# Routing moved into the attention block, and p @ w_ple_proj with it

### Which function is being tuned?

```python
h = h + mixed @ w_out
m = rmsnorm(h, g_ffn)
h = h + hier_moe(m, ...)      # top group of 4, then top 2 of its 8 experts
gate = sigmoid(rmsnorm(h, g_ple) @ w_ple_gate)
h = h + gate * (p @ w_ple_proj)
# in hier_moe
p_grp = softmax(x @ w_rg + b_rg);  g_w, g_id = top_k(p_grp, 1)
e_w, e_id = top_k(softmax(le_of_group), 2)
gates = g_w * e_w / sum(e_w)
expert = g_id * EXPERTS_PER_GROUP + e_id     # rows are gathered into blocks of 128 per expert
y[row] += gate * (silu(xb @ w_gate[e]) * (xb @ w_up[e])) @ w_down[e]
```

### What was edited?

The routing block is gone as a block: its constants, its products and its VectorE chain run at the end of the attention block, in memory laid out so that they don't meet what attention still uses. The picks use fewer operations. Ranks are read from PSUM without a copy. The slot table has 32 columns (each expert's first 128 rows) instead of 48 in two halves; row numbers are split in two bfloat16 terms, and the one-hots are made in bfloat16 by three wide VectorE operations instead of 36 on VectorE and 18 on GpSimd. The slots of overflow blocks are made in the overflow branch, which runs only if there are any. The first two experts' weights, their gathers and the first two splits of weights are issued in the attention block too. The product p @ w_ple_proj is computed there from a transposed p loaded from memory, copied by ScalarE, stored to a buffer in memory, and loaded tile by tile in the last stage, which no longer transposes p or multiplies by w_ple_proj. At the start, the identity's load is counted with the other constants (six instead of five), and its two users wait for all of them.

```diff
-                    pe.wait_ge(s_ident, 16)
+                    pe.wait_ge(s_const, 16 * N_CONST)
@@ attention block, SyncE
+                sp.dma_start(wp_raw[:].rearrange("p k n -> p (k n)"), A["w_ple_proj"]).then_inc(s_wp, 16)
...
+                sp.dma_start(pT_raw[:].rearrange("p k n -> p (k n)"), A["p_T"]).then_inc(s_pt, 16)
+                sp.wait_ge(sc_done, len(units))
+                load_part(sp, slice(0, 1), 0, w_g[0], s_wg[0])
+                load_part(sp, slice(0, 1), 1, w_u[0], s_wu[0])
...
+                sp.wait_ge(rs_ready, 2)
+                    sp.dma_start(m_dram.rearrange("(t p) n -> p t n", p=P)[:, :, D:MW], h_rs_rows[:]).then_inc(s_rs, 16)
+                for T in range(T_ALL):
+                    sp.wait_ge(pp_copied, T + 1)
+                    r = pp_rows(T)
+                    sp.dma_start(pp_dram[T * P:(T + 1) * P, :][r, :], y_sb[T % 2][r, :]).then_inc(s_pp[T % 2], 16)
@@ GpSimd
+                pool.wait_ge(s_rs, 16)
+                pool.wait_ge(xg_zero, 2)
+                pool.wait_ge(slots_ready, 1)
+                for e in range(2):
+                    pool.indirect_dma_start(out=x_g[e][:], out_offset=None, in_=m_dram,
...
@@ TensorE
+                def pp_product(T):
+                    out, cols = p_sc[T % 2][pp_rows(T), :], pp_cols(T)
+                    if T >= 2:
+                        pe.wait_ge(pp_copied, T - 1)
+                    for n in range(2):
+                        for k in range(PLE // P):
+                            o, cs = out[:, n * CHUNK:(n + 1) * CHUNK], slice(n * CHUNK, (n + 1) * CHUNK)
+                            pe.matmul(o, pT_hi[:, k, cols], wp_hi[:, k, cs], start=(k == 0), stop=False)
+                            pe.matmul(o, pT_hi[:, k, cols], wp_lo[:, k, cs], start=False, stop=False)
+                            ins = pe.matmul(o, pT_lo[:, k, cols], wp_hi[:, k, cs], start=False, stop=(k == PLE // P - 1))
+                    ins.then_inc(pp_done, 1)
+                pe.wait_ge(p_lo, 2)
...
+                pp_product(0)
+                pp_product(1)
+                pe.wait_ge(a_ready, 1)
...
+                ins.then_inc(rank_done, 1)
+                pp_product(2)
+                pp_product(3)
+                pe.wait_ge(at_copied, turns_to["rows", T_ALL - 1] + 1)
+                for n in range(2 * T9):
+                    if n % T9 == 0:
+                        pe.wait_ge(bm_ready, 2 + n // T9)
+                    for s in range(2):
+                        ins = pe.matmul(p_tab[:, 0:E_ALL], R[:, n, :], Bm[:, n, s, :], start=(n == 0 and s == 0), stop=(n == 2 * T9 - 1 and s == 1))
+                ins.then_inc(tab_done, 1)
+                for T in range(4, T_ALL):
+                    pp_product(T)
@@ ScalarE
+                def pp_copy(T):
+                    act.wait_ge(pp_done, T + 1)
+                    if T >= 2:
+                        act.wait_ge(s_pp[T % 2], 16 * (T // 2))
+                    r = pp_rows(T)
+                    act.activation(y_sb[T % 2][r, :], p_sc[T % 2][r, :], ACT.Copy).then_inc(pp_copied, 1)
+                pp_copy(0)
+                pp_copy(1)
...
+                pp_copy(2)
+                pp_copy(3)
+                act.wait_ge(s_wg[0], 16)
+                for c in range(2):
+                    act.activation(w_hi[c][:], w_g[0][:, KC * c:KC * c + KC, :], ACT.Copy).then_inc(hi_ready, 1)
+                for T in range(4, T_ALL):
+                    pp_copy(T)
@@ VectorE
+                V.tensor_tensor(out=Bm[:], in0=oh[:].rearrange("p c t e -> p (c t) e").unsqueeze(2).to_broadcast([P, 2 * T9, 2, E_ALL]),
+                                in1=w18[:].unsqueeze(3).to_broadcast([P, 2 * T9, 2, E_ALL]), op=ALU.mult).then_inc(bm_ready, 1)
+                for c in range(2):
+                    V.tensor_tensor(out=R[:, c * T9:(c + 1) * T9, :], in0=K["iota128"].unsqueeze(1).to_broadcast([P, T9, P]),
+                                    in1=r_in[:, c, :].unsqueeze(2).to_broadcast([P, T9, P]), op=ALU.is_equal).then_inc(bm_ready, 1)
-                for t in range(T9):
-                    for c in range(2):
...
-                        V.tensor_scalar(B[n % 4][:, 0, :], iota_b, col, y_val[:, c, t:t + 1], ALU.is_equal, ALU.mult).then_inc(oh_ready, 1)
-                        V.tensor_scalar(B[n % 4][:, 1, :], iota_b, col, m_val[:, t:t + 1], ALU.is_equal, ALU.mult).then_inc(oh_ready, 1)
@@ last stage
-                    for k in range(PLE // P):
-                        ins = pe.transpose(p_plt[:, k * P:(k + 1) * P], pl[par][:, k * P:(k + 1) * P], ident[:])
-                        for k in range(KB):
+                        for k in range(KD):
+                    if i is not None or T + 2 < T_ALL:
+                        load_pp(T + 2, par)
-                        dve.tensor_tensor(out=o5[par][:, cs], in0=sg[:, cs], in1=p_pp[:, cs], op=ALU.mult).then_inc(gp_ready, 1)
+                        dve.tensor_tensor(out=o5[par][:, cs], in0=sg[:, cs], in1=pp[par][:, cs], op=ALU.mult).then_inc(gp_ready, 1)
```

More of the change, by code:

```diff
@@ L690, in build @@
         GRP = 4
+        mixT = [sb(p2, f"attn_mixed_T{i}", [P, AW // P, P]) for i in range(2)]
+        sb(p2, "space", [P, CHUNK])
         aT = [sb(p2, f"aT{i}", [P, 2, GRP, P]) for i in range(2)]
[L692 to L695, removed]
+        x_r, h_sb, m_sb = [None, None], [None, None], [None, None]
@@ L696, in build @@
+        for i in (1, 0):
+            x_r[i], h_sb[i], m_sb[i] = sb(p2, f"x_res{i}", [P, D]), sb(p2, f"h{i}", [P, D]), sb(p2, f"h_times_g{i}", [P, D])
+        at_hT = nc.sbuf_base
         hT = sb(p2, "hT", [P, KD, P])
         g_ffn = sb(p2, "g_ffn_sb", [P, D])
+        at_top = nc.sbuf_base
+        p2.close()
+        mid.close()
+        late = ctx.enter_context(ExitStack())
+        w_g, w_u, w_d = [sb(late, "w_gate0", [P, KD, F])], [sb(late, "w_up0", [P, KD, F])], [sb(late, "w_down0", [P, 2, KF, CHUNK])]
@@ new lines, in build @@
+        moe = ExitStack()
+        w_g.append(sb(moe, "w_gate1", [P, KD, F]))
+        w_u.append(sb(moe, "w_up1", [P, KD, F]))
+        w_d.append(sb(moe, "w_down1", [P, 2, KF, CHUNK]))
+        x_g = [sb(moe, f"x_gathered{i}", [P, MW]) for i in range(2)]
+        y_sb = [sb(moe, f"y{i}", [P, D]) for i in range(2)]
+        NCH, RING, KC = 6, 4, 4
+        w_hi = [sb(moe, f"w_hi{i}", [P, KC, CHUNK], F32R) for i in range(2)]
+        T9 = T_ALL
+        m_idx = sb(moe, "m_row_of_slot", [P, N_BLK], I32)
@@ new lines, in build @@
+        y_idx = sb(moe, "y_row_of_slot", [P, N_BLK], I32)
+        over = sb(moe, "overflow_blocks", [P, 1 + N_OVER], I32)
+        gv = sb(moe, "group_onehots", [P, T9, EG])
+        hot = sb(moe, "expert_in_group_onehots", [P, 2, T9, EPG])
+        rank, rb = sb(moe, "ranks", [P, 2, T9]), sb(moe, "rank_blocks", [P, 2, T9])
+        tot0 = sb(moe, "totals", [P, E_ALL])
+        assert nc.sbuf_base <= at_hT
+        s_wg = [sem("w_gate_loaded0"), sem("w_gate_loaded1")]
+        s_wu = [sem("w_up_loaded0"), sem("w_up_loaded1")]
@@ new lines, in build, with load_part @@
+        s_wd = [sem("w_down_loaded0"), sem("w_down_loaded1")]
+        s_xg = [sem("x_gathered0"), sem("x_gathered1")]
+        xg_zero, hi_ready = sem("x_gathered_zeroed"), sem("w_hi_ready")
+        def load_part(sp, e, part, out, s_w):
+            sp.dma_start(out[:].rearrange("p a n -> p (a n)") if part < 2 else out[:].rearrange("p a b n -> p (a b n)"),
+                         A["w_experts"][e, part, :, :].rearrange("a p n -> (a p) n")).then_inc(s_w, 16)
+        p3 = ExitStack()
+        wp_hi = sb(p3, "w_ple_proj_hi", [P, PLE // P, D], F32R)
@@ new lines, in build @@
+        pT_hi = sb(p3, "pT_hi", [P, PLE // P, SEQ + NS], F32R)
+        over_raw = ExitStack()
+        pT_raw = sb(over_raw, "pT_raw", [P, PLE // P, SEQ + NS])
+        over_raw.close()
+        pT_lo = sb(p3, "pT_lo", [P, PLE // P, SEQ + NS], F32R)
+        sb(p3, "up_to_hT", [P, (at_hT - nc.sbuf_base) // 4])
+        R = sb(p3, "rank_onehots", [P, 2 * T9, P], BF16)
+        sb(p3, "up_to_top", [P, (at_top - nc.sbuf_base) // 4])
+        over_raw = ExitStack()
+        wp_raw = sb(over_raw, "w_ple_proj", [P, PLE // P, D])
@@ new lines, in build @@
+        over_raw.close()
+        wp_lo = sb(p3, "w_ple_proj_lo", [P, PLE // P, D], F32R)
+        c3 = sb(p3, "routing_constants", [P, A["c_route"].shape[1]])
+        tri_f = sb(p3, "tri_f32", [P, P])
+        tri = sb(p3, "tri", [P, P], BF16)
+        ones_b = sb(p3, "ones_bf16", [P, P], BF16)
+        a_b = sb(p3, "assigned_bf16", [P, T9, E_ALL], BF16)
+        r4 = [sb(p3, f"r4_{i}", [P, T9, EG]) for i in range(3)]
+        r8 = [sb(p3, f"r8_{i}", [P, T9, EPG]) for i in range(3)]
+        r32 = sb(p3, "group_experts", [P, T9, E_ALL])
@@ new lines, in build @@
+        oh = sb(p3, "expert_onehots", [P, 2, T9, E_ALL])
+        r64 = sb(p3, "onehot_products", [P, 2, T9, E_ALL])
+        cmp8 = sb(p3, "compares8", [P, E_ALL, 8])
+        cmp9 = sb(p3, "compares9", [P, 2, T9, 8])
```

(227 more changed lines are left out.)

335 lines of the change are left out of this document (160 added, 175 removed).

### Where does the old version spend its time?

How to read it: one execution, slowest core, us unless ns; L and a number is a source line. 1 busy time by engine, 2 the same in 40 slices (tenths; PEclk the granted TensorE clock), 3 DMA queues, 4 the chain that set the end, 5 groups by cost and what they waited for, 6 DMA issues and landing times. The chain is left out here.

```text
span 1415.5 us, 18630 instructions
## 1 busy us (share of the span) xinstructions
PE 1301.7 (92%) x6716; PEld 968.1 (68%) x6716; DVE 880.0 (62%) x851; ACT 772.2 (55%) x888; POOL 214.0 (15%) x227
## 2 busy tenths in 40 slices
PE   7999899999999999717999999999999999939998
PEld 4776666755555666515788787878878788727886
DVE  5535311134535667276888888888888888735543
ACT  5435311144444656204777777777777777734452
POOL 3000100000000000023222222222222222100000
PEclk9999899979999999956999999999999999959999
DMA  8766466241112101184799999999999999631441
GB/s 303 253 238 247 165 209 225 102 172 45 45 54 80 46 3 43 50 357 166 297 369 376 374 380 378 379 380 376 377 377 381 375 372 368 255 115 70 162 153 45
DMA packets 62681, 324.29 MB, mean 229 GB/s; under 512 B 12399, under 2 KB 13839, under 8 KB 48782
## 3 DMA queue, kind: packets, MB, share of 16 engines
q1 hardware_dynamic: 44190, 272.94, 49.9%
q0 software_dynamic: 18432, 50.56, 9.7%
HBM read 304.96 MB, written 35.51 MB: 241 GB/s over the span
## 5 line engine op out<-in xcount | busy, mean ns | idle before, releaser
L1256 DVE TENSOR_TENSOR w_lo<-w_gate,w_hi 128x2048 fp32r<-128x2048 f32 x64 | 146.6, 2293 | 35.6 <-ACT w_hi L1252 35.6
L1256 DVE TENSOR_TENSOR w_lo<-w_down,w_hi 128x2048 fp32r<-128x2048 f32 x64 | 146.4, 2288 | 12.5 <-ACT w_hi L1252 12.5
L930 DVE TENSOR_TENSOR_SCAN keep<-keep 128x512 f32<-128x512 f32 (+3 forms) x96 | 88.5, 964 | 91.5 <-ACT beta L891 91.5
L1256 DVE TENSOR_TENSOR w_lo<-w_up,w_hi 128x2048 fp32r<-128x2048 f32 x64 | 143.6, 2286 | 0.6 <-ACT w_hi L1252 0.6
L1252 ACT ACTIVATE w_hi<-w_gate 128x2048 fp32r<-128x2048 f32 x64 | 122.2, 1913 | 28.2 <-PEq L1369 28.2
L397 PE MATMUL p_z<-w_in_hi,xT_hi 128*128 128x512 f32 (+1 forms) x288 | 119.1, 414 | 9.3 <-DVE w_in_lo L522 9.3
L1252 ACT ACTIVATE w_hi<-w_up 128x2048 fp32r<-128x2048 f32 x64 | 122.6, 1918 | 0.0
L1252 ACT ACTIVATE w_hi<-w_down 128x2048 fp32r<-128x2048 f32 x64 | 122.6, 1916 | 0.0
L398 PE MATMUL p_z<-w_in_lo,xT_hi 128*128 128x512 f32 (+1 forms) x288 | 114.2, 397 | 0.0
L399 PE MATMUL p_z<-w_in_hi,xT_lo 128*128 128x512 f32 (+1 forms) x288 | 114.1, 396 | 0.0
L1267 PE MATMUL p_y<-w_hi,hiddenT_hi 128*128 128x512 f32 x256 | 104.4, 408 | 2.1 <-DVE hiddenT_lo L1508 2.1
(11 more groups left out here) (271 smaller groups left out, 2552.5 us busy)
## 6 DMA issues: line engine op xcount, KB each, us to landing
w_gate<-in_w_experts SPq DMA_DIRECT2D x32, 2048.0 KB, 13.5
w_up<-in_w_experts SPq DMA_DIRECT2D x32, 2048.0 KB, 16.8
w_down<-in_w_experts SPq DMA_DIRECT2D x32, 2048.0 KB
v_sb<-in_cache_kT SPq DMA_DIRECT2D x64, 256.0 KB, 6.2
w_in_raw<-in_cache_v SPq DMA_DIRECT2D x64, 256.0 KB, 4.1
xT_raw<-in_xT_all POOLq DMA_DIRECT2D x16, 512.0 KB, 5.7
y_loaded<-expert_rows SPq DMA_DIRECT2D x8, 1024.0 KB, 7.1
x_res<-in_x_all POOLq DMA_DIRECT2D x9, 512.0 KB, 5.4
```

Source lines behind the costliest of these rows:

```text
L930: ins = dve.tensor_tensor_scan(out=row, data0=row, data1=row, initial=first, op0=ALU.mult, op1=ALU.bypass)
L1256: dve.tensor_tensor(out=w_lo[slot][:], in0=chunk_of(c, par), in1=w_hi[slot][:], op=ALU.subtract).then_inc(lo_ready, 1)
```

### How fast was the old version?

| | |
|---|---|
| median of three runs | 1416.88 us |
| profiled execution, its own time | 1417.37 us |
| its span in the trace | 1415.5 us |
| TensorE busy | 1301.7 us (92%) |
| VectorE busy | 880.0 us (62%) |
| ScalarE busy | 772.2 us (55%) |
| GpSimd busy | 214.0 us (15%) |
| HBM traffic over the span | 241 GB/s |

### What was predicted before the run?

The prediction took TensorE to bound the last stage and a serial VectorE chain to hold up routing, where no engine is full. Its sum was 1417 - 23 (last stage) - 11 (routing) = 1383 us, range 1366 to 1402.

### Did it help?

New time over old: 0.9847, so faster.

The changed kernel takes 1396.4 us (median of four runs, 1391.26 to 1397.26) against 1417.26 us for the kernel before (median of four runs here): ratio 0.9847, 95% interval 0.982 to 0.9874. The profiled execution took 1391.26 us, the lowest of the four, with a span of 1389.4.

The account below looks back on a forecast made before the run.

Parts of the forecast that it names:

- 23 in the last stage: Last stage: 108 products and 18 transposes leave TensorE's stream; 23 us of their 25 counted as saved.
- 11 in the routing: Routing stage: no stage boundary, about half the VectorE steps; first expert product near 644 us instead of 655, 11 us saved.
- 1417 - 23 - 11: Whole kernel: time before, less the last stage's saving and the routing's, giving 1383 us.
- a larger wait for constants at the start: Start of the kernel: in the slower case, a larger constant wait there adds 3 us.
- a loop through sigmoid, output and next sum: Last stage: this loop, with two table loads, is about as long as a tile's remaining 11.4 us of TensorE work.
- 0.215: Last stage: spacing in us between product starts at full clock, used to price the 108 products at 23 us.
- the 50 instructions in 10 us: TensorE at full clock: 50 instructions fit in 10 us, given as support for product starts about 0.215 us apart.
- 18.7 predicted: Routing: slot table put at 619 us, counted from the last logits copy at 600.27 us.
- 35.7: Routing: five products behind the slot table and their paced stores put at 636 us; last logits copy at 600.27.
- 43.7: Routing: first expert product near 644 us instead of 655, with the last logits copy at 600.27.
- The experts simply shift: Experts' stage: it only moves in time with the earlier first expert product; no gain or loss of its own.
- The way to the slower side: Whole kernel: low clock, moved products 46 us, first expert product near 670, last stage gains 10; about 1422 us; slower 0.04.

### Why was the prediction right in the main, and what its sum left out?

The prediction was 1383 us, from 1417 less 23 in the last stage less 11 in the routing; 1396.4 was measured, inside the range of 1366 to 1402. The direction was right, and both gains were of about the right size. What is missing is a loss of 13.6 us that no term held; that the result still lies in the range, 5.6 us from its slow end, is luck as far as this loss goes. With that loss alone taken out the kernel takes 1382.8 us, and so close an agreement with 1383 is luck in part: the last stage gave 3.0 us more than predicted, the routing 1.5 less between medians (9.5 instead of 11), and the kernel before took 1418.3 us on that chip.

- **The main cause of the miss: a wait put in front of attention.** The changed kernel makes VectorE wait (`dve.wait_ge(s_c3, 32)`), before its first scan, for two routing constants that nothing needs until 300 us later. Their loads were issued at 299.67 and 300.14 us, behind 4 MB of w_out, 0.5 MB of g_ffn and 1 MB of w_ple_proj on the same queue, and landed around 314. VectorE idled 19.27 us, and ScalarE and TensorE, which need its scans, stood 18 us each. Moving that one wait to the routing, with every load left in its place, gives 1382.8 us, 13.6 less than the changed kernel; putting such a wait alone, for another load of that queue, into the kernel before costs it 13.0 us. The failed step of the prediction is its sum, "1417 - 23 - 11": it counts from a last logits copy at 600.27 us, as if attention stayed as it was, and has nothing for new waits in the blocks ahead. It did name a larger wait for constants at the start, for 3 us, as part of a slower case; that is another wait, in the projections, and no cost of it can be seen (attention began at 294.61 us after and at 296.94 before; as the stage ahead differs by some 7 us between executions, 3 us would not show). The Trainium skill states that on each DMA engine "descriptors are consumed in ring order" (DMA: Bandwidth & Descriptors, section "Queues, rings and completion order"). The trace agrees: the 64 KB landed 14.1 us after their issue, behind the larger loads issued before them. The Trainium skill also states that VectorE's instruction queue is strictly first in, first out (TensorE: Matmul & The Clock Gate, section "Architectural detail: the array is 16× 32×32, not 1× 128×128"). The trace agrees: the scan, whose inputs were there at 296.4 us, began at 314.83, behind the cast.

- **The last stage: 23 us predicted, 26.0 measured** when the kernel before is given that stage alone. Of 25 us of TensorE work only 23 were counted, for fear that a loop through sigmoid, output and next sum would take over. It didn't: a tile takes 12.0 us instead of 14.74, and TensorE is busy through the whole of it. It is near, though: a next sum that ended at 1341.95 us was transposed at 1342.45, right behind the last product ahead of it. The products start about 0.227 us apart, not 0.215, so their price was a little low too; the 50 instructions in 10 us that were to bear out 0.215 include eight short transposes.

- **The routing: 11 us predicted, 14.8 in the trace** between the last logits copy and the first expert product (54.8 to 40.0 us). The parts were near: slot table 17.6 us behind the last logits copy against 18.7 predicted, last copied product 33.5 against 35.7, first expert product 40.0 against 43.7. The products that came in are not free: without them, and with the late wait, the kernel takes 1372.4 us, 10.4 less than with them. They fill most of the 25.5 us in which TensorE, in the kernel without them, waits for the VectorE chain, the gather and the end of the block, but the five tiles behind the slot table run past the gather and hold up the experts: in the changed kernel the gather landed near 638 us, the last product was copied at 646.5, and the experts' block began only at 647.3. So the shorter last stage gains 26.0, and the products in their new place cost 10.4, of which 6.4 are traced to the routing; 3.0 more are a longer wait of ScalarE at the entry of the last stage (14.5 us instead of 11.4), whose cause stays open. One more loss shows in the trace and was not tried: at the start of the experts VectorE first splits w_gate (647.32 to 651.81 us), and the low parts of the first rows, whose input was ready at 649.68, begin only at 651.73, so TensorE waits 4.47 us for them, where it waited 2.46 before.

- **The experts simply shift:** right. From the first expert product to the last copy of an expert's rows it is 590.8 us before and 590.6 after.

- **The way to the slower side** supposed the low clock for the moved products (its terms, 15 later, 10 gained and 3, give 1425 us and not the 1422 that it states). The granted clock in the routing stretch was 0.93, against 0.50 before, when TensorE mostly stood there. With the products left out it was 0.50 again.

Together, between the medians of these kernels, each against the next: 1418.3 - 26.0 (last stage shortened) - 19.9 (routing rewritten, without the products; from 1392.3 to 1372.4) + 10.4 (the products in their new place) + 13.6 (the early wait) = 1396.4. As each term is the difference of two neighbours, they add up of themselves and don't confirm one another. By these terms the routing nets 9.5 us (19.9 less 10.4), where the trace shows 14.8 in its stretch and 3.0 lost behind it; the 2.3 us between are less than the 4 to 7 us by which runs of most of these kernels differ.

### What carries over to other kernels?

When work is moved into an earlier block, read each new wait where it stands in its engine's stream, not where its data is used: a wait for data that is needed far later stops everything behind it, and here 1.0% of the kernel hung on two lines whose place was free. A constant that is wanted late is waited for late. One that is wanted early would belong ahead of the large loads of its queue; that was not tried here. Work moved under a chain is worth what it saves less the part of it that outlasts the chain: 26.0 less 10.4 here.

### What did the runs show of the hardware that was not expected?

The moved products brought TensorE's clock up: the mean granted clock over the routing stretch was 0.93 with them, and 0.50 (the low level, 1.2 GHz) in the kernel before and in the kernel without them, where TensorE mostly waits in that stretch. The first of them still started 0.43 us apart, at a granted clock of 0.50 (612.6 to 615.3 us); from 617 us on they started 0.23 us apart, at the full 2.4 GHz (1.00 from 620 us). Yet they did not carry it into the experts: between the end of the last of them at 645.46 us and the first expert product at 653.01 TensorE did only eight transposes (1.06 us), and the first expert products started 0.43 us apart again (653.60 to 654.03 us), at 0.50, as they did before the change.
